# Row rings of 7 and 9, one operand buffer, and the sample's loads and last gathers reordered, in a decoder step on one core

## The diff under test

The U ring has 7 buffers and the V ring 9. The space comes from Z, now one buffer of 4 KB per partition, from `rg`, whose values are read from PSUM by DVE (`th_ready`), from smaller root scratch, and from an arena of 4096 columns. ACT makes Z for a group only after the V rounds of the group before are done. The last V group of tile 7 runs as one round (4 V rows) per head in the sample's expert stage, and the U gathers of the sample come after it on POOL without V gathers between them. The sample's constants, states and cached latents, issued by SP all in a row after tile 7, are now placed between weight pieces of tile 7's expert stage (`load_sample(0)` to `(5)`) and between the sample's first weight pieces (`load_sample(6)` to `(9)`); the raw rotary pages wait for another signal, and the sample's last weight pieces and norm weights are issued in another order.

```diff
-U_RING, V_RING = 6, 8
+U_RING, V_RING = 7, 9
-        rg = sb("rg", [P, 512])
-        arena = sb("arena", [P, 4352])
+        arena = sb("arena", [P, 4096])
-        Z = sb("Z", [P, 2, GS * GS])
+        Z = sb("Z", [P, GS * GS])
...
-                    sizes = PROJECT + [8, 8] + [4] * SEQS + [4] * 6 + OUT + [0] * len(sum(PEER, []))
-                    before, after = [SLOTS * TILES - at - sum(sizes)], []
+                    sizes = PROJECT + [8, 8] + [4] * SEQS + [4] * 6 + OUT + [4, 0] * 8 + [0, 0, 0]
+                    before, after = [], []
...  # SP, front(t)
                 for w in range(PQ_0 + 2, PIECES):
                     load_piece(t, w)
+                    if t == TILES - 1:
+                        load_sample(w - PQ_0 - 2)
...
+            def load_sample(i):
+                if i == 0:
+                    ...  # the 7 small constants, s_const_in
+                elif i <= 4:
+                    for b in range(SEQS):
+                        sp.dma_start(Rs[:, i - 1, b, :], state[b, 2 * i - 2:2 * i].rearrange("h k v -> (h k) v")).then_inc(s_state_in, 16)
+                else:
+                    load_latents(i - 5)
...
-            for b in range(PG_RING - 1):
-                load_latents(b)
             for w in range(O_0):
                 load_piece(TILES, w)
+                if w in (1, 3, 5, 7):
+                    load_sample(6 + w // 2)
             store_y(TILES - 2)
-            sp.wait_ge(gate_in, TILES)
+            sp.wait_ge(rotated, TILES + 1)
...
+            load_piece(TILES, O_0)
+            sp.wait_ge(sT_ready, 2)
             sp.dma_start(table[:], ffn_w.partition_broadcast(P)).then_inc(ffn_in, 16)
-            for w in range(O_0, PIECES):
+            for w in range(O_0 + 1, PIECES):
                 load_piece(TILES, w)
...  # POOL
                         v_rows(t, g, j)
                         if g + 1 < GROUPS:
                             u_rows(t, (g + 1) * GS + j)
-                        else:
+                        elif t + 1 < TILES:
                             u_rows(t + 1, j)
+            for j in range(GS):
+                u_rows(TILES, j)
             for j in range(GS):
                 v_rows(TILES, 0, j)
...  # PE
             spread_sample()
             for r in range(8):
-                v_round(TILES - 1, GROUPS - 1, r)
-            for r in range(8):
                 v_round(TILES, 0, r)
...  # ACT
                 act.wait_ge(coefT_done, group_no(t, g) + 1)
-                if group_no(t, g) >= 2:
-                    act.wait_ge(v_done, (group_no(t, g) - 1) * GS)
+                if group_no(t, g) >= 1:
+                    act.wait_ge(v_done, group_no(t, g) * GS)
...
-                own.done(act.activation(th[0:n, :], bank(0, n), ACT.Tanh, scale=0.5))
-                own.raises(act.activation(rg[0:n, :], bank(0, n), ACT.Copy), rg_ready, t + 1)
+                own.raises(act.activation(th[0:n, :], bank(0, n), ACT.Tanh, scale=0.5), th_ready, t + 1)
...  # DVE: the gate product moves from group_gate to the end of the projection and reads PSUM
+                dve.wait_ge(th_ready, t + 1)
+                do_signal(rg_ready, t + 1, dve.scalar_tensor_tensor, out=th[0:n], in0=th[0:n], scalar=1.0, in1=bank(0, n),
+                          op0=ALU.add, op1=ALU.mult)
...
-            make_coefs(TILES - 1, GROUPS - 1)
             hand_sample()
-            dve.wait_ge(v_done, SLOTS * TILES - GS)
-            do(dve.memset, Z[:, 0, :], 0.0)
+            dve.wait_ge(v_done, SLOTS * TILES)
+            do(dve.memset, Z[:], 0.0)
```

More of the change, by code:

```diff
@@ L136, in hybrid_decoder_step @@
         rv = sb("rv", [P, 512])
-        rg = sb("rg", [P, 512])
         th = sb("th", [P, 512])
         R = sb("R", [P, 4, 64])
-        root_x = sb("root_x", [P, 72])
-        root_y = sb("root_y", [P, 72])
-        root_t = sb("root_t", [P, 72])
+        root_x = sb("root_x", [P, 16])
+        root_y = sb("root_y", [P, 16])
+        root_t = sb("root_t", [P, 16])
         ms8 = sb("ms8", [P, 16])
@@ L157, in hybrid_decoder_step @@
         spread = sb("spread", [ST, P])
-        arena = sb("arena", [P, 4352])
+        arena = sb("arena", [P, 4096])
         junk = arena[:, 3072:4096]
-        junk_lat = arena[:, 4096:4352]
+        junk_lat = arena[:, 3840:4096]
         qbuf = arena[:, 0:768].rearrange("p (h d) -> p h d", h=H)
@@ L166, in hybrid_decoder_step @@
         kpr = gate_x[:, :, :].rearrange("p h k -> p (h k)")[:, 32:64]
-        ropet = arena[:, 3328:3840]
-        kd = arena[:, 3840:4352]
+        ropet = arena[:, 1536:2048]
+        kd = arena[:, 3328:3840]
         sqk = xT[:, :, :].rearrange("p c q -> p (c q)")[:, 0:512]
@@ L214, in hybrid_decoder_step @@
         qp4 = kflat[:, 5120:6144]
-        raw_rows = [arena[:, 1536:1792], arena[:, 1792:2048]] + [a[:, i * 256:(i + 1) * 256] for a in (rv, rg, th) for i in range(2)]
+        raw_rows = [arena[:, 1536:1792], arena[:, 1792:2048]] + [a[:, i * 256:(i + 1) * 256] for a in (rv, table, th) for i in range(2)]
         sqn = [rq, rk]
@@ L220, in hybrid_decoder_step @@
         ss_k = arena[:, 3456:4032].rearrange("p (a b c) -> p a b c", a=2, b=BATCH)
-        root_s = (arena[:, 4032:4320], mix[:, 0:288], lat[:, 0:288])
+        root_s = (table[:, 600:888], mix[:, 0:288], lat[:, 0:288])
         vflat = vN[:, :, :].rearrange("p t c -> p (t c)")
@@ L266, in hybrid_decoder_step @@
         latT_ready = sem("latT_ready")
+        th_ready = sem("th_ready")
         rg_ready = sem("rg_ready")
@@ L376, in sites @@
                 else:
-                    sizes = PROJECT + [8, 8] + [4] * SEQS + [4] * 6 + OUT + [0] * len(sum(PEER, []))
-                    before, after = [SLOTS * TILES - at - sum(sizes)], []
-                    assert before[0] >= 0
+                    sizes = PROJECT + [8, 8] + [4] * SEQS + [4] * 6 + OUT + [4, 0] * 8 + [0, 0, 0]
+                    before, after = [], []
                 for n in sizes + before + after:
@@ L382, in sites @@
                     bounds.append(max(at, 0))
-            assert at == SLOTS * TILES, at
+            assert at == SLOTS * TILES + GS, at
             return bounds
@@ L472, in store_y @@
                         sp.dma_start(y[c], ybuf[32 * c:32 * c + 8]).then_inc(y_stored, 16)
[L474 to L484, removed]
             def page_no(b, j):
@@ L496, in load_raw @@
                                  cache_rope[bass.ds(page_no(b, j), 1)].rearrange("o p c -> (o p) c")).then_inc(raw_in[b // 2], 16)
-            for b in range(PG_RING - 1):
-                load_latents(b)
+            def load_sample(i):
+                if i == 0:
+                    for dst, src in ((cross_s[0:ST], s_decay_cross), (same_s[0:ST], s_same),
+                                     (dec_state_s, s_decay_state), (dec_k_s[0:ST], s_decay_k),
+                                     (dec_in_s[0:ST], s_decay_in), (rpages, rope_pages), (mask4, mask_new)):
+                        sp.dma_start(dst, src).then_inc(s_const_in, 16)
+                elif i <= 4:
[3 more added lines that the diff above has]
+                    load_latents(i - 5)
+            load_tile(0)
+            for t in range(TILES):
+                front(t)
             for w in range(O_0):
                 load_piece(TILES, w)
+                if w in (1, 3, 5, 7):
+                    load_sample(6 + w // 2)
             store_y(TILES - 2)
-            sp.wait_ge(gate_in, TILES)
+            sp.wait_ge(rotated, TILES + 1)
             for b in range(2):
@@ L602, in v_round @@
                             pe.wait_ge(v_in[v % V_RING], 16 * (v // V_RING + 1))
-                        mm = pe.matmul(acc[32 * c:32 * c + 32, half, :], Z[:, g % 2, at:at + GS],
+                        mm = pe.matmul(acc[32 * c:32 * c + 32, half, :], Z[:, at:at + GS],
                                        v_ring[:, v % V_RING, half * 512:(half + 1) * 512], start=False, stop=last)
@@ L984, in make_Z @@
                         of = slice(32 * i, 32 * i + 32)
-                        out = Z[of, g % 2].rearrange("p (c x) -> p c x", c=4)[:, :, i:i + 253:36]
+                        out = Z[of, :].rearrange("p (c x) -> p c x", c=4)[:, :, i:i + 253:36]
                         src = coefT[of, g % 2].rearrange("p (c r) -> p c r", c=4)
                     else:
-                        out, src = Z[:, 0, 32 * i:32 * i + 904:129], coefT[:, 0, i:GS:4]
+                        out, src = Z[:, 32 * i:32 * i + 904:129], coefT[:, 0, i:GS:4]
                     ins = act.activation(out, src, ACT.Copy)
@@ L1004, in groups @@
                         make_Z(*divmod(at // GS - 1, GROUPS))
-                    if at % GS == 0:
+                    if at % GS == 0 and at <= SLOTS * TILES:
                         gelu(*divmod(at // GS - 1, GROUPS))
@@ L1243, in _ @@
             act.activation(xn[:, 1, 512:1024], bank(1), ACT.Copy).then_inc(xn_spread, 1)
-            make_Z(TILES - 1, GROUPS - 1)
-            put_y(TILES - 1)
             gelu(TILES, 0)
```

(22 more changed lines are left out.)

## The program it belongs to

```python
h = x + jnp.concatenate([mla_out, silu(rg) * head_group_norm(ret_o, ret_norm_w)], -1) @ w_o
xb = rms_norm(h, ffn_norm_w)
# peer_block: per head the 16 best of sub_keys1 x sub_keys2
experts = e1 * PEER_KEYS + e2                       # (n, 8, 16)
g = jax.nn.softmax(vs, axis=-1)
act = gelu(einsum('nd,nhkd->nhk', xb, peer_u[experts]))
y = h + einsum('nhk,nhkd->nd', g * act, peer_v[experts])
```

## The kernel as it stood

| | before |
|---|---|
| time, median of 3 runs | 3940.61 us (3920.89 to 3949.74) |
| the profiled execution, its time and its span | 3936.05 us, 3934.3 us |
| granted TensorE clock, mean share of full speed | 0.803 |
| busy: PE, DVE, POOL, ACT | 66%, 61%, 59%, 11% |
| DMA | 1366.42 MB, mean 347 GB/s |

### Its profile

One profiled execution on the slowest core, in us unless ns is written; L12 is line 12 of the kernel. 1 busy time (PEld: TensorE's weight loads), 2 busy tenths in 40 slices (PEclk: granted clock), 3 DMA queues, 4 the chain that ended last, 5 costly groups with the idle time before them and its releaser, 6 DMA issues.

```text
span 3934.3 us, 35384 instructions
## 1 busy us (share of the span) xinstructions
PE 2581.0 (66%) x11810; PEld 1307.8 (33%) x11810; DVE 2403.1 (61%) x6238; ACT 419.5 (11%) x962; POOL 2305.3 (59%) x2118
## 2 busy tenths in 40 slices
PE   5746666666666666667667666676667655587767
PEld 4632233313342234223342334233423322244431
DVE  3585566555666475666656476756666565676562
ACT  1101000110011000110011000100011000032000
POOL 0056765576547755676647755675567663455436
PEclk9778887888888888787787878887788877677758
DMA  4589999899999999999989999999999999578759
GB/s 149 190 313 349 397 411 359 341 393 411 352 359 380 407 380 360 360 390 411 357 332 391 410 361 382 365 391 395 351 367 379 409 363 345 184 242 305 307 188 355
DMA packets 376009, 1366.42 MB, mean 347 GB/s; under 512 B 61074, under 2 KB 72530, under 8 KB 348178
## 3 DMA queue, kind: packets, MB, share of 16 engines
q0 software_dynamic: 304128, 1107.43, 72.9%
q1 hardware_dynamic: 71698, 256.73, 17.0%
HBM read 1357.80 MB, written 6.18 MB: 347 GB/s over the span
## 4 chain that ended last, share of the span: by engine, by line
POOL 28%; DMA 26%; PE 19%; issue 12%; DVE 11%; SPq 2%; ACT 1%; DVEq 0%; POOLq 0%; ACTq 0%
DMA v_ring<-down_rows,codesT 17%; POOL u_ring L548 14%; POOL v_ring L559 14%; PE ps L603 6%; PE ps L626 5%; DMA u_ring<-up_rows,codes 5%; DMA wbuf<-weights 4%; PE ps L782 3%; DVE arena L1258 2%; PE ps L829 2%; DVE u_ring L1291 1%; DVE root_t L1258 1%; DVE idx L1258 1%; SPq L491 1%; SPq L487 1%
## 5 line engine op out<-in xcount | busy, mean ns | idle before, releaser
L1291 DVE CUSTOM_DVE_ANT_0 u_ring<-u_ring,xn 128x1024 f32<-128x1024 f32 x1056 | 1269.8, 1222 | 925.3 <-DMA u_ring<-up_rows,codes 924.7
L603 PE MATMUL ps<-v_ring,Z 128*32 128x512 f32 x4224 | 1188.5, 764 | 848.4 <-DMA v_ring<-down_rows,codesT 660.3
L548 POOL DMA_INDIRECT u_ring<-up_rows,codes x1056 | 1174.7, 1112 | 863.9 <-DVE dots L1291 298.2
L559 POOL DMA_INDIRECT v_ring<-down_rows,codesT x1056 | 1128.5, 1069 | 752.6 <-PE ps L603 446.1
L603 PEld LDWEIGHTS ps<-v_ring,Z 128*32 128x32 f32 x4224 | 192.0, 123 | 1593.6 <-DMA v_ring<-down_rows,codesT 1098.0
L626 PE MATMUL ps<-wbuf,xT 128*128 128x256 f32 (+1 forms) x2016 | 513.2, 418 | 228.7 <-DMA wbuf<-weights 153.1
L626 PEld LDWEIGHTS ps<-wbuf,xT 128*128 128x128 f32 (+1 forms) x2016 | 400.2, 205 | 366.1 <-issue 164.8
L782 PE MATMUL ps<-xT,wbuf 128*128 128x128 f32 (+1 forms) x2304 | 331.0, 305 | 26.1 <-DMA wbuf<-weights 25.2
L782 PEld LDWEIGHTS ps<-xT,wbuf 128*128 128x128 f32 x2304 | 312.5, 219 | 104.6 <-issue 75.5
L1083 ACT ACTIVATE arena<-arena,nb 128x128 f32<-128x128 f32 (+7 forms) x64 | 49.6, 775 | 502.4 <-DVE nb L1262 502.4
L1258 DVE MAX8 vals<-arena 128x8 f32<-128x128 f32 (+1 forms) x288 | 69.0, 280 | 44.3 <-ACT arena L1121 42.2
(11 more groups left out here) (284 smaller groups left out, 2104.0 us busy)
## 6 DMA issues: line engine op xcount, KB each, us to landing
wbuf<-weights SPq DMA_DIRECT2D x216, 1024.0 KB
u_ring<-up_rows,codes POOLq DMA_INDIRECT x1056, 8.3
v_ring<-down_rows,codesT POOLq DMA_INDIRECT x1056, 8.3
table<-ffn_w SPq DMA_DIRECT2D x9, 512.0 KB, 7.2
resid<-x_prompt SPq DMA_DIRECT2D x8, 512.0 KB, 6.7
table<-decay_in SPq DMA_DIRECT2D x8, 512.0 KB, 10.0
y_prompt<-arena SPq DMA_DIRECT2D x8, 512.0 KB
kT<-cache_latent SPq DMA_DIRECT2D x56, 64.0 KB, 6.8
```

Source lines behind the costliest of these rows:

```text
L548: pool.indirect_dma_start(out=u_ring[:, i % U_RING, :], out_offset=None, in_=up_rows, in_offset=bass.IndirectOffsetOnAxis(ap=codes[:, of, ...
L559: pool.indirect_dma_start(out=v_ring[:, v % V_RING, :], out_offset=None, in_=down_rows, in_offset=bass.IndirectOffsetOnAxis(ap=codesT[:, t ...
L603: mm = pe.matmul(acc[32 * c:32 * c + 32, half, :], Z[:, g % 2, at:at + GS], v_ring[:, v % V_RING, half * 512:(half + 1) * 512], start=Fals ...
L1291: dve.tensor_tensor_reduce(u, u, xn[:, 1 if t == TILES else t % 2], 1.0, 0.0, ALU.mult, ALU.add, dots[:, k:k + 1]).then_inc(dot_done, 1)
```

## Forecast, written ahead of the run

It took the gathers, with DMA busy 0.97 of the time, to set the pace in the prompt tiles. 3940.6 - 25 (rings) - 16 (end) - 14 (loads) = 3886 us; it predicted 3888 us, range 3835 to 3935.

## Measured

The kernel now needs 3.5% less time.

| | before | after |
|---|---|---|
| time, median of 10 runs | 3941.87 us (3920.89 to 3954.74) | 3797.48 us (3789.23 to 3814.11) |
| ratio to before | | 0.9645, 95% interval 0.962 to 0.9669 |
| span of the profiled execution | 3934.3 us | 3792.5 us |
| mean DMA rate over the span | 347 GB/s | 360 GB/s |
| granted TensorE clock | 0.803 | 0.810 |

What follows compares the result with a forecast made beforehand.

Steps and rivals of the forecast that it cites:

- The step that failed: Prompt tiles: DMA busy 0.97, so 3% or 78 us is left; the seventh U and ninth V buffer gain 25 us.
- The third of the room that was expected: Prompt tiles: the added U and V buffers fill about a third of the 78 us left, 25 us.
- The single Z buffer at no cost: Making Z waits for the group before's last V round; the filled V ring absorbs it, so nothing is counted.
- The strongest case for slower: DMA saturated, 32 makings of Z each holding ACT and V stream 3 us: adds 96 us, about 4007 us; slower 0.08.
- The end: Sample's U gathers without V gathers save 42 us; eight V rounds in its expert stage add 26 us; net 16 us.
- The loads of the sample spread between weight pieces: Sample's first weight pieces come earlier; longest wait for weights was 25.3 us, 14 us put on it.
- all three terms: Gains of 25 us from the rings, 16 us net at the end, 14 us from spreading the sample's loads.
- the term that was least worked out: Prompt tiles: one more U and one more V buffer, put at 25 us.

## Afterwards

### Why the direction was right and the size was not

**The main cause.** The kernel gained 144 us, from 3941.9 to 3797.5 us, and 97 us of them come from one more U buffer and one more V buffer: with both rings put back and all the rest of the change kept, the kernel took 3894.8 us, and its prompt tiles ended at 3091.2 us as before. POOL issues the U and V gathers in one program order and stops when either ring is full, because DVE or PE is at other work (a stop of 18 us behind weight matmuls of PE, for one). The gathers in flight bridge the start of each stop; in the rest of it the DMA rate falls, to 203 GB/s in that one. With one buffer more in each ring, a stop of the same length in the same place left 261 GB/s, and the stretches of 10 us under 300 GB/s fell from 33 to 14. That the rings are the cause is shown by putting them back; that they work by bridging stops is read from the traces.

**The step that failed.** The forecast read a DMA share of 0.97 over the prompt tiles as 3% of room, 78 us, and put a third of that, 25 us, on the rings. Measured: 97 us. Its picture, buffers that fill what the DMA engines leave idle, was right; the size was not. Two things were wrong in it.

- The scale. Stretches of 10 us in which the engines are full read shares of 1.00 to 1.04, at 408.7 GB/s on average. A mean of 377 GB/s over the prompt tiles is 8% under that, 200 us in 2,580 us, not 78. Even against its own full reading of 1.02 the share of 0.97 would leave only 5%, some 130 us (an estimate). The rate against the best rate of the same kernel gives the room; the share does not. The page before had it in its 40 slices, in GB/s: 411 in three slices of the prompt tiles, 332 to 360 in others.

```profile
GB/s 149 190 313 349 397 411 359 341 393 411 352 359 380 407 380 360 360 390 411 357 332 391 410 361 382 365 391 395 351 367 379 409 363 345 184 242 305 307 188 355
```

- The mean. 171 of 258 stretches ran at 400 GB/s or more and 33 under 300 GB/s, where 146 us were lost. That the gathers set the pace was true two thirds of the time; in the holes POOL was stopped (for 4.7 to 18.3 us in one piece at each of 21, for PE or DVE in 20 of them) by a full ring, which the page had shown as two waits of 446 us and 298 us for the whole run. The third of the room that was expected was a guess with no row behind it; about half of the 200 us came.

The Trainium skill, page "DMA: Bandwidth & Descriptors", section "Where 436 GB/s comes from", says that between HBM and on-chip memory the HBM side binds at about 358 GB/s for each core, half of the 716 GB/s of a stack, and 435 GB/s is the ceiling of the fabric. By that rule the kernel before, at 377 GB/s in the prompt tiles, would have had no room at all, which would have argued for no gain. The trace disagrees: with one core at work, it held 408.7 GB/s in its full stretches, mostly gathering rows of 4 KB from HBM. Half of a stack is a share for two cores; no run here has a second core at work.

**The single Z buffer at no cost** in the prompt tiles: right. With 6 and 8 buffers and the single Z, the prompt tiles ended at the same 3091.2 us as with two Z buffers, and with 7 and 9 buffers PE's wait for Z in them was 159.5 us, against 158.7 us before. The strongest case for slower, 3 us for each of 32 makings of Z, didn't come.

**The end.** The forecast moved the last V group of tile 7 out of the sample's U gathers. It took 42 us off that stretch, which it counted as 86.4 us, one gather too long; 37.9 us came off the true 85.2 us. It added 26 us of V rounds to the sample's expert stage; only 10.7 us were added. The price of the rounds was about right (25 to 28 us by their rows); what failed is that it left the queries at the price of the low clock. With the rounds among them the granted clock of the stage rose from 0.53 to 0.72, and the queries of the eight heads fell from 53.2 to 37.6 us. It also called the transfers of the V gathers hidden; PE now waits 6.0 us for weights there, where it hadn't waited. With the last V group put back at the end alone, the kernel took 3827.4 us: the move is worth 30 us, not 16.

**The loads of the sample spread between weight pieces**, at 14 us: near, but with luck in it, as 14 was chosen under a longest wait of 25.3 us and not worked out. With the loads in a row again the kernel took 3811.4 us, 14 us more, though the intervals overlap and the traces show 8 to 11 us.

**The range** of 3835 to 3935 us missed by 38 us. Of the 90 us between the likeliest time, 3888 us, and the measured one, 72 us are the rings (97 for 25) and 14 us the last V group (30 for 16). The gain had the forecast sign in all three terms, so the direction was no luck, but two thirds of it came from the term that was least worked out.

The parts add up: 97 us of rings, 30 us of the last group, 8 to 14 us of loads, 135 to 141 us of 144.

### What to carry to other kernels

Take a saturated engine's room from a table in short windows: the rate of its best stretches against its mean, and how much is lost in holes; a busy share near 1 over a long stretch hides both. Where one engine issues several streams in order, a full ring of one stream stops them all, so look at the waits on every ring and at how long they last; here a buffer more in either ring paid about alike (50 and 43 us), though stops of 18 us still left holes. A second buffer of an operand that nobody waits longer without is memory for such a ring, as Z was here. And when work moves into a stretch of PE with a low granted clock, price the stretch again as a whole, as the clock may move with it.

### What the runs showed of the hardware

- The DMA share of the profile goes over 1: 1.02 with 415 GB/s in one stretch, 0.97 with 397 GB/s in another. Full is about 1.02 to 1.03 here, the reading of 155 of the 182 stretches at 1.00 or more in the kernel before.
- The rate of the full stretches hardly depends on how many gathers the rings allow in flight: 405.5 GB/s with rings of 5 and 7 (one execution), 408.7 with 6 and 8 in the kernel before, 408.6 with 7 and 9.
- PE's records without a gap do not mean a high clock. In the expert stage of the kernel before and in that with the last group at the end, PE was busy for 58.00 of 58 us, nearly all of it with matmuls 32 columns wide, and the granted clock was 0.53, near the level of 1.2 GHz. Each of these matmuls has its own weight load, and the loads took 54.36 us of the 58. With one round of matmuls 512 columns wide between the heads, PE was busy for 58.03 of 64 us, its weight loads for 41.59 us, and the clock was 0.72, a mixture of both levels. The Trainium skill, page "TensorE: Matmul & The Clock Gate", Part 1, says that the gate between 1.2 and 2.4 GHz follows how busy the array was; if busy is what the profile counts as busy, the trace disagrees, as the stretch with the fuller row had the lower clock. What the gate counts instead is not shown by these runs.
